# Heavy and row weight chunks alternate, ten raw slots, plain float32 gate and value in a hybrid-block kernel

### What does this kernel compute?

```python
u = rmsnorm(x, norm_g)                                   # x: 1024 x 1024, float32
b_a, c_a, xin_a, z_a, val_b, gate_b, z_b, q_x, z_x, g_a, g_b, g_x = split(u @ w_in)   # 12 x 1024 columns
ya = (silu(z_a) * b_a * causal_dwconv3(c_a * xin_a)) @ w_out_a
yb = causal_dwconv31(val_b * sigmoid(gate_b)) + conv_b_b
yb = (silu(z_b) * silu(layernorm(yb))) @ w_out_b
k, v = split(rmsnorm(mem, mem_norm_g) @ w_kv)            # 256 rows of memory
yx = (silu(z_x) * attention(q_x, k, v)) @ w_out_x        # 4 heads of 256
merged = sigmoid(g_a) * ya + sigmoid(g_b) * yb + sigmoid(g_x) * yx
out = rmsnorm(x + merged @ w_o, final_g)
```

### What was edited?

The order of the chunks is new, with paired and k chunks each followed by a row chunk. There are ten raw slots, each low part is written over its raw chunk, and a slot comes free only when its product is done. Gate and val become whole chunks in plain float32. The first pair works on x times the gain, before the norm, and its products are scaled by the inverse root mean square afterwards. x and mem arrive already turned to channels first; mem is not normed before its products (its scale goes onto the scores and probabilities). The convolution runs in two halves of the channels and starts after the second pair. out_a and out_x are as before: in plain float32 and from the raw slot.

```diff
-RAW_SLOTS = 4
-SPLIT_SLOTS = 4
+RAW_SLOTS = 10
+HI_SLOTS = 4
...
-CHUNK_ORDER = (in_turns("gate", "val") + one_tile("g_a", 0) + one_tile("k", 0) + one_tile("g_a", 1) + one_tile("k", 1)
-               + tiles("v") + in_turns("c_a", "x_a")
-               + tiles("z_a", "b_a", "z_b", "q", "z_x") + in_turns("out_a", "g_x")
+CHUNK_ORDER = ([("gate", 0, 0), ("val", 0, 0)]
+               + [("gate", 0, 1), ("g_a", 0, 0), ("val", 0, 1), ("g_a", 0, 1),
+                  ("gate", 1, 0), ("g_a", 1, 0), ("val", 1, 0), ("g_a", 1, 1),
+                  ("gate", 1, 1), ("z_b", 0, 0), ("val", 1, 1), ("z_b", 0, 1)]
+               + [("k", 0, 0), ("z_b", 1, 0), ("k", 0, 1), ("z_b", 1, 1),
+                  ("k", 1, 0), ("z_a", 0, 0), ("k", 1, 1), ("z_a", 0, 1)]
+               + [("c_a", 0, 0), ("z_a", 1, 0), ("x_a", 0, 0), ("z_a", 1, 1),
+                  ("c_a", 0, 1), ("b_a", 0, 0), ("x_a", 0, 1), ("b_a", 0, 1),
+                  ("c_a", 1, 0), ("b_a", 1, 0), ("x_a", 1, 0), ("b_a", 1, 1),
+                  ("c_a", 1, 1), ("x_a", 1, 1)]
+               + tiles("q", "v", "z_x") + in_turns("out_a", "g_x")
...
-WHOLE = ("c_a", "x_a", "out_a", "out_x")
+WHOLE = ("gate", "val", "c_a", "x_a", "out_a", "out_x")
...
+        raw = sbuf("raw", [P, RAW_SLOTS, CHUNK], at=at)
+        w_lo = sbuf("w_lo", [P, RAW_SLOTS, CHUNK], F32R, at=at)
+        w_hi = sbuf("w_hi", [P, HI_SLOTS, CHUNK], F32R)
...
+            def load(c):
+                if c >= RAW_SLOTS:
+                    sp.wait_ge(chunk_done, c - RAW_SLOTS + 1)
+                sp.dma_start(raw[:, c % RAW_SLOTS, :], weights[c]).then_inc(raw_loaded[c % RAW_SLOTS], 16)
...
+            load_xt(0)
+            sp.dma_start(raw[:, 0, first_half], weights[0][:, first_half]).then_inc(first_half_loaded, 16)
+            load_xt(1)
+            sp.dma_start(raw[:, 0, second_half], weights[0][:, second_half]).then_inc(raw_loaded[0], 16)
+            for c in range(1, 4):
+                load(c)
+            sp.dma_start(param[:], params).then_inc(param_loaded, 16)
+            for c in range(4, 6):
+                load(c)
+            sp.dma_start(mem_cols[:], mem_t).then_inc(mem_cols_loaded, 16)
+            for c in range(6, 9):
+                load(c)
+            sp.dma_start(mem_rows[:], mem).then_inc(mem_rows_loaded, 16)
...
+            def past(c, ahead):
+                round_to(c + ahead)
+                multiply_taps(conv_steps(c)[0])
+                act.wait_ge(chunk_done, c + 1)
...
-                        pe.matmul(into, w_hi[:, slot, cols], u_parts[:, at, :], start=at == 0, stop=False)
...
-                        last = pe.matmul(into, w_lo[:, slot, cols], u_hi[:, at, :], start=False, stop=at == KB - 1)
...
+                rows = xt_gained if j == 0 and kind in ("gate", "val") else u
+                wait_loaded(pe, c)
+                for at in range(KB):
+                    for b in range(PAIR):
+                        cols = slice((at * PAIR + b) * P, (at * PAIR + b + 1) * P)
+                        last = pe.matmul(into[:, b, :], raw[:, c % RAW_SLOTS, cols], rows[:, at, first:WIN],
+                                         start=at == 0 and b == 0, stop=at == KB - 1 and b == PAIR - 1)
```

More of the change, by code:

```diff
@@ L117 @@
 ACT_TAPS = 20
-CONV_FROM = CHUNK_AT["k", 0, 1]
-PER_CHUNK = {"g_a": (6, 1), "k": (8, 4), "v": (9, 6), "c_a": (9, 7), "x_a": (9, 7)}
-PER_CHUNK_LATER = (4, 2)
+CONV_HALVES = 2
+HALF_KB = KB // CONV_HALVES
+ACT_PRODUCTS = ACT_TAPS * HALF_KB
+OWN_TAPS = (TAPS_B - ACT_TAPS) * HALF_KB
+ADDS = ACT_TAPS - 1
+PRODUCT_SLOTS = 4
+CONV_FROM = CHUNK_AT["val", 0, 1]
+CHUNK_STEPS = {"gate": (7, 3), "val": (7, 3), "g_a": (3, 2), "z_b": (3, 2), "k": (9, 5), "c_a": (6, 4), "x_a": (6, 4),
+               "z_a": (3, 2), "b_a": (3, 2), "q": (3, 1), "v": (6, 3)}
 def conv_steps(c):
-    kind, n, h = CHUNK_ORDER[c]
-    steps = [PER_CHUNK[key] for key in ((kind, n, h), (kind, n), kind) if key in PER_CHUNK] + [PER_CHUNK_LATER]
-    return steps[0] if c >= CONV_FROM else (0, 0)
+    return CHUNK_STEPS.get(CHUNK_ORDER[c][0], (0, 0)) if c > CONV_FROM else (0, 0)
 def products_by(c):
     return sum(conv_steps(n)[0] for n in range(c + 1))
-WARM_UP = 19
+WARM_UP = 12
 F32 = mybir.dt.float32
@@ L147, in end_of, with pair_at, build @@
     return CHUNK_AT[(kind, n, 1)]
-def build(nc, x_own, x_halo, mem, weights, params, norm_gains, final_g, out):
+def pair_at(kind, j):
+    return CHUNK_AT[(kind, *HALVES[j])]
+def build(nc, x_t, x_own, mem_t, mem, weights, params, norm_gains, final_g, out):
     from contextlib import ExitStack
@@ L211, in build @@
[L211 to L226, removed]
@@ L272, in build @@
         turn = ctx.enter_context(nc.psum_tensor("turn", [P, 2, COLS], F32))
[L273 to L280, removed]
+        score = main[:, 4:6, :].rearrange("p b (h m) -> p (b h) m", m=MEM)
+        x_mean_square = turn[:, 0, 0:WIN]
+        mem_scale_sum = turn[:, 1, 0:MEM]
+        ln_mean = turn[:, 0:1, 0:TOK]
+        ln_var = main[:, 4, 0:TOK]
+        bank = {("g_a", 0): 4, ("g_a", 1): 5, ("z_b", 0): 4, ("z_b", 1): 5, ("k", 0): 0, ("k", 1): 2,
+                ("z_a", 0): 4, ("z_a", 1): 5, ("b_a", 0): 4, ("b_a", 1): 5, ("q", 0): 4, ("q", 1): 5,
+                ("v", 0): 0, ("v", 1): 2, ("z_x", 0): 0, ("z_x", 1): 1, ("out_a", 0): 2, ("out_a", 1): 3,
+                ("g_x", 0): 0, ("g_x", 1): 1, ("g_b", 0): 4, ("g_b", 1): 5, ("out_x", 0): 0, ("out_x", 1): 1,
+                ("out_b", 0): 2, ("out_b", 1): 3, ("o", 0): 4}
+        pair_banks = {"gate": (0, 2), "val": (1, 3), "c_a": (0, 2), "x_a": (1, 3)}
         def one_bank(kind, n):
@@ L285, in last_quarter, with two_banks @@
         def last_quarter(q):
[L287 to L295, removed]
+            return main[:, (5, 0)[q], 0:QUARTER]
+        def two_banks(kind, n):
+            return main[:, bank[kind, n]:bank[kind, n] + 2, :]
         def pair_bank(kind, j):
-            first = {"c_a": 2, "x_a": 4}[kind]
-            return main[:, first + j % 2, 0:PAIR * WIN_A].rearrange("p (b t) -> p b t", b=PAIR)
+            width = WIN if kind in ("gate", "val") else WIN_A
+            return main[:, pair_banks[kind][j % 2], 0:PAIR * width].rearrange("p (b t) -> p b t", b=PAIR)
         def half(n):
@@ L487, in _ @@
+            for c in range(CHUNKS - 8, CHUNKS):
+                load(c)
             sp.dma_start(final_gain[:], final_g.to_broadcast([P, D])).then_inc(final_loaded, 16)
@@ new lines, in gate_pair, with mem_round @@
+            def gate_pair(j):
+                past(pair_at("gate", j), 5 if j else 1)
+                if j == 0:
+                    act.wait_ge(gate_scaled, 1)
+                if j >= 2:
+                    act.wait_ge(glu_done, j - 1)
+                act.activation(gate[:, j % 2, :, :], pair_bank("gate", j) if j else gate[:, 0, :, :],
+                               ACT.Sigmoid).then_inc(gate_done, 1)
+            def mem_round(blocks_of):
+                act.wait_ge(mem_cols_loaded, 16)
+                for b in blocks_of:
+                    act.activation(mem_hi[:, b, :], mem_cols[:, b, :], ACT.Copy,
+                                   scale=gains[:, KB + b:KB + b + 1]).then_inc(mem_hi_done, 1)
@@ L648, in _ @@
-            for n in range(2):
-                tile_ready("z_b", n)
-                act.activation(silu_z_b[:, half(n)], one_bank("z_b", n), ACT.Silu).then_inc(z_b_done, 1)
+            gate_pair(0)
+            past(pair_at("val", 0), 2)
+            gate_pair(1)
+            row_past("g_a", 0, 0)
+            past(pair_at("val", 1), 5)
+            mem_round(range(KB // 2))
+            row_past("g_a", 0, 1)
+            gate_a_rows(0)
+            gate_pair(2)
+            mem_round(range(KB // 2, KB))
@@ new lines, in _ @@
+            row_past("g_a", 1, 0)
+            past(pair_at("val", 2), 5)
+            mem_square()
+            row_past("g_a", 1, 1)
+            gate_a_rows(1)
+            gate_pair(3)
+            act.wait_ge(mem_squared, MB)
+            act.activation(mem_rootms, mem_sumsq, ACT.Sqrt, scale=1.0 / D, bias=eps[:]).then_inc(mem_root, 1)
+            row_past("z_b", 0, 0)
+            past(pair_at("val", 3), 5)
+            row_past("z_b", 0, 1)
+            swish_z_b(0)
+            row_past("k", 0, 0)
@@ new lines, in _ @@
+            row_past("z_b", 1, 0)
+            row_past("k", 0, 1)
+            round_k(0)
+            row_past("z_b", 1, 1)
+            swish_z_b(1)
+            act.wait_ge(mem_scale_summed, MB)
+            act.activation(mem_scale[:], mem_scale_sum, ACT.Copy).then_inc(mem_scale_done, 1)
+            row_past("k", 1, 0)
+            row_past("z_a", 0, 0)
+            row_past("k", 1, 1)
+            round_k(1)
+            row_past("z_a", 0, 1)
+            swish_z_a(0)
+            copy_c(0)
@@ new lines, in _ @@
+            row_past("z_a", 1, 0)
+            past(pair_at("x_a", 0), 5)
+            row_past("z_a", 1, 1)
+            swish_z_a(1)
+            begin_conv_a(0)
+            copy_c(1)
+            row_past("b_a", 0, 0)
```

(288 more changed lines are left out.)

822 lines of the change are left out of this document (310 added, 512 removed).

### What did one profiled run look like?

How to read it: one execution, slowest core, us unless ns; L and a number is a source line. 1 busy time by engine, 2 the same in 40 slices (tenths; PEclk the granted TensorE clock), 3 DMA queues, 4 the chain that set the end, 5 groups by cost and what they waited for, 6 DMA issues and landing times.

```text
span 294.6 us, 4075 instructions; the slowest of 8 cores (291.4 to 294.6 us)
## 1 busy us (share of the span) xinstructions
PE 277.6 (94%) x1554; PEld 230.9 (78%) x1554; DVE 226.7 (77%) x273; ACT 208.9 (71%) x332; POOL 0.7 (0%) x6
## 2 busy tenths in 40 slices
PE   8999799999999999999889989699999999999992
PEld 8889799898998889999657766586676687547892
DVE  2466879989999999994888897894644775078974
ACT  4659898899998678748887665889634863355553
POOL 0000000000000000000000000000000000000000
PEclk9999799999999999999999999799999999999998
DMA  5999899999867405999999999999986999799901
GB/s 153 326 324 344 275 297 248 265 295 307 276 198 232 143 1 156 265 301 286 304 306 343 320 320 306 326 341 356 317 321 215 308 305 313 260 324 288 315 29 71
DMA packets 11728, 78.66 MB, mean 267 GB/s; under 512 B 1439, under 2 KB 1567, under 8 KB 2621
## 3 DMA queue, kind: packets, MB, share of 16 engines
q1 hardware_dynamic: 11709, 78.41, 83.8%
HBM read 77.88 MB, written 0.52 MB: 266 GB/s over the span
## 4 chain that ended last, share of the span: by engine, by line
PE 60%; DMA 20%; DVE 8%; ACT 7%; issue 3%; SPq 1%; DVEq 0%; ACTq 0%
DMA raw<-weights 20%; PE main L1125 10%; PE main L1083 9%; PE main L1067 9%; PE main L1062 8%; PE main L1061 8%; DVE w_lo L770 6%; ACT w_hi L535 3%; PE main L1139 3%; PE main L1146 3%; PE main L1140 3%; PE main L1108 2%; PE main L1114 1%; PE turn L1153 1%; ACT conv_b L663 1%
## 5 line engine op out<-in xcount | busy, mean ns | idle before, releaser
L770 DVE TENSOR_TENSOR w_lo<-raw,w_hi 128x2048 fp32r<-128x2048 f32 x47 | 106.8, 2286 | 22.4 <-ACT w_hi L535 22.3
L535 ACT ACTIVATE w_hi<-raw 128x2048 fp32r<-128x2048 f32 x47 | 89.9, 1917 | 38.4 <-DMA raw<-weights 38.3
L1061 PE MATMUL main<-w_hi,u_parts 128*128 128x512 f32 x128 | 53.5, 418 | 1.6 <-ACT w_hi L535 1.6
L521 ACT ACTIVATE tap_products<-glu,param 128x128 f32<-128x128 f32 x152 | 46.8, 396 | 8.1 <-DVE conv_b L743 8.0
L1062 PE MATMUL main<-w_hi,u_parts 128*128 128x512 f32 x128 | 51.2, 400 | 0.0
L1067 PE MATMUL main<-w_lo,u_parts 128*128 128x512 f32 x128 | 35.7, 400 | 1.5 <-DVE w_lo L770 1.4
L1061 PEld LDWEIGHTS main<-w_hi,u_parts 128*128 128x128 f32 x128 | 24.6, 192 | 9.1 <-ACT w_hi L535 2.3
L1067 PEld LDWEIGHTS main<-w_lo,u_parts 128*128 128x128 f32 x128 | 23.4, 188 | 9.7 <-DVE w_lo L770 4.7
L1062 PEld LDWEIGHTS main<-w_hi,u_parts 128*128 128x128 f32 x128 | 24.6, 192 | 5.8 <-issue 0.7
L1125 PEld LDWEIGHTS main<-u,raw 128*128 128x128 f32 x256 | 28.8, 191 | 0.1
L1125 PE MATMUL main<-u,raw 128*128 128x130 f32 x256 | 28.8, 275 | 0.0
(11 more groups left out here) (187 smaller groups left out, 380.8 us busy)
## 6 DMA issues: line engine op xcount, KB each, us to landing
raw<-weights SPq DMA_DIRECT2D x61, 1024.0 KB, 8.2
raw_after_a<-weights SPq DMA_DIRECT2D x5, 1024.0 KB, 10.8
raw_after_taps<-weights SPq DMA_DIRECT2D x5, 1024.0 KB, 10.4
raw<-weights SPq DMA_DIRECT2D x2, 512.0 KB, 8.5
mem_rows<-mem SPq DMA_DIRECT2D x2, 512.0 KB, 17.8
x_res<-x_own SPq DMA_DIRECT2D x1, 512.0 KB, 4.7
final_gain<-final_g SPq DMA_DIRECT2D x1, 512.0 KB, 14.6
out<-out_rows SPq DMA_DIRECT2D x2, 256.0 KB, 2.2
```

The costliest lines, as they stand in the source:

```text
L521: act.activation(tap_products[:, tap % 2, c, :], window, ACT.Copy, scale=weight).then_inc(tap_multiplied, 1)
L535: act.activation(w_hi[:, m % SPLIT_SLOTS, :], raw_chunk(n), ACT.Copy).then_inc(hi_done, 1)
L770: dve.tensor_tensor(w_lo[:, m % SPLIT_SLOTS, :], raw_chunk(n), w_hi[:, m % SPLIT_SLOTS, :].bitcast(F32), ALU.subtract).then_inc(lo_done, 1)
L1061: pe.matmul(into, rows_hi[:, at, rows], hi, start=at == 0, stop=False)
```

### What were the times without the change?

| | before |
|---|---|
| time, median of 2 runs | 298.06 us (297.80 to 298.31) |
| the profiled execution's own time | 296.4 us |
| its span on the slowest core (core 3) | 294.6 us |
| PE / PEld busy | 277.6 (94%) / 230.9 (78%) |
| DVE / ACT busy | 226.7 (77%) / 208.9 (71%) |
| DMA | 78.66 MB, mean 267 GB/s |
| mean of one `w_hi` (ACT L535) / `w_lo` (DVE L770) of 128x2048 | 1.917 us x47 / 2.286 us x47 |
| one whole out_a or out_x chunk (PE L1083, 8 records in the chain) | 3.43 us |
| chain of waits | PE 60%, DMA 20%, DVE 8%, ACT 7% |

### What was predicted before the run?

The kernel before was taken as bound in turns, by TensorE on heavy chunks and by weight supply on row chunks. 298 - 9 (start) - 6.5 (later starving) + 1 gave about 283 to 284 us; predicted 284, range 278 to 292.

### Did it help?

New time over old: 1.0101, so slower.

| | before | after |
|---|---|---|
| time, median | 298.12 us (10 runs; 297.94 without one of 311.75) | 300.72 us (11 runs, 300.33 to 302.55) |
| span of the slowest core in the profile | 294.6 us | 299.0 us |
| ratio to before, 95% interval | | 1.0101 [1.0078, 1.0123] |
| PE / DVE / ACT busy, us | 277.6 / 226.7 / 208.9 | 274.3 / 209.0 / 188.4 |
| MB moved, GB/s | 78.66, 267 | 80.24, 268 |

The kernel became 1.0% slower, where 284 us was forecast. VectorE lost 18 us of work and ScalarE 21, and the end did not move with them. In some executions of most of these kernels, the kernel before among them, the granted clock of some cores falls to about 0.81 of full for a long stretch and the time grows by some per cent; their times and spans are left out of the comparisons, so some experiments are told by one execution or by single cores.

A forecast was written before the change was run, and what follows sets the result against it.

The forecast's parts named there:

- the sum had 1: Whole kernel: the forecast's sum, 298 - 9 - 6.5 + 1, adds 1 us, with TensorE's work staying near 262 us.
- That early surplus: Row and heavier chunks alternated behind ten slots: weights arriving early, while DMA engines idled before, should feed the late rows.
- The 2.80 us of a row chunk: Kernel before: TensorE's time for a row chunk, read at 98.29 to 101.09 us, against 3.25 us for 1 MB.
- some 17 us: Kernel before: time put to the start, as eight pairs are 33 us of work and end at 52.66 us.
- 52.66 less 33: Kernel before: the eight gate and val pairs end at 52.66 us and are 33 us of work.
- 8 us of start, a gain of 9: Start: TensorE begins on x not yet normed at about 7 us; start estimated at 8 us, gaining 9.
- I expect 5 to remain: From 52.66 us to the end: some 12 us lost to starving shrink to 5, a gain of 6 to 7.
- mostly off the path: ScalarE and VectorE lose eight splits each, 1.9 and 2.3 us apiece, said to lie mostly off the path.
- The rival named in the prediction: Slots wait for TensorE, ScalarE rounds five chunks ahead, VectorE falls behind; about 296 us; within 2% had chance 0.14.

### Why was the prediction wrong?

**The main cause.** The changed order saves waiting for weights, as forecast, but it stacks the 31-tap convolution onto the splits of the row chunks, in two queues that are worked in order; what TensorE no longer waits for from the DMA engines, it waits for from VectorE and ScalarE. With VectorE's first taps moved later, and with the convolution's additions on VectorE and its products on ScalarE cut to 4 of 128 columns, the changed kernel took 288.0 us, and 300.7 us without these edits. The cost is in two parts that cover each other: a stall of TensorE at 51 us, behind a tap that waits, and the load of the convolution after it. With the taps moved alone nothing was won (303.0 us in one execution); with small additions alone the time was 296.5 us; with both it was 292.8 us in one execution; with small products too, 288.0, which still holds the longer last stage told of below. How much of the last 4.8 us would be had by placing the convolution elsewhere, with all its work kept, was not tried. The same cuts were not made in the kernel before either; that the convolution costs little there is read from its trace alone, where TensorE is busy at full clock for all of 52.5 to 137.4 us.

**Where it goes, on the slowest cores.** TensorE's first product on weights starts at 8.9 us instead of 12.2 (3.3 less), but at half the clock (2.2 more). Its work at full pace is 3 us more. What waits and a lower clock cost among the gate and val chunks, the new stall apart, shrinks from 5.5 to 1.1 us. The new stall at 51 us costs 8.7 us and the half clock after it 2.9. In the late row chunks the kernel before lost 12.2 us (70.2 us from 137.4 to 207.6, for 58 us of work); the kernel after loses 5.3 at the q chunks, with its clock at half for part of it. The last stage is 2.2 us longer. The sum is 3.3 less, 2.2 and 3.0 more, 4.4 less, 11.6 more, 6.9 less and 2.2 more: 4.4 us, and TensorE's end moved from 289.2 to 293.4 us.

**The steps that held.** TensorE's work was put at about 262 us at full pace, and it is 262: the sum of its chunks, with the waits and the half clock taken out. Against the kernel before that is 3 us more, though, and the sum had 1. The gate and val chunks were put at 4.35 us each in plain float32, scaled from the c_a chunks by columns; they take 4.19 to 4.30 us, or 0.26 to 0.27 us for each of the 16 products with 158 columns. The Trainium skill, "FP8 and Floating Point Precision", section TensorE Precision Notes, says that true FP32 makes 4 passes through the array. Four passes of 158 columns at 2.4 GHz would be 0.263 us, an estimate from that page, and this trace agrees. That early surplus would feed the late rows held too: the kernel after waits for no row chunk's landing after 60 us.

**Two readings behind the forecast.** The 2.80 us of a row chunk were read at 98.29 to 101.09 us, which is one half of a v chunk (a v chunk works on two blocks of memory rows); it has the same twelve products of 512 columns as a row chunk, and in the changed kernel a row chunk does take 2.80 us (108.95 to 111.75). The "some 17 us" of start do not follow from 52.66 less 33, which is 19.7; 2.1 us of turning mem are in between, and the trace has 12.2 us to the first product and 5.5 us of waits and lower clock, which is 17.7. So both values stand, the one by the likeness of the two chunks.

**The step that failed: "8 us of start, a gain of 9".** The forecast let the start cost 8 us, where the kernel before lost some 17. At the end of the gate and val stage (14 chunks, 77.7 us) TensorE had done 54 us of work, so it had lost 24 us and not 8. Some 12 of these are the start itself: the first product at 8.9 us and not at 7, the half clock under it and small waits. The other 11.6 are the stall at 51 us and the half clock after it. The estimate looked at when weights land and what TensorE does with them, and did not follow the queues between. The row chunk (g_a) that TensorE stood for had landed, and its high part was made 2 us before TensorE needed the low part. VectorE was idle, held for 12.8 us by a tap of the convolution, whose input stood in ScalarE's queue behind the rounding of a chunk that landed only at 52.9 us. The Trainium skill, "TensorE: Matmul & The Clock Gate", section Architectural detail, says that ScalarE and VectorE take their queues strictly in order; the row with 12.79 us of idle time in front of a tap, with a `w_lo` behind it that was ready to run, agrees. The change wrote ScalarE's rounding five chunks ahead, and so tied ScalarE's small outputs to the landing of far later chunks.

**The step that failed: "I expect 5 to remain".** From the end of the gate and val stage on, 12 us of starving for weights were to shrink to 5. The number came out, by luck: 5.3 us are lost at the q chunks. But TensorE stands there for the splits and the convolution and not for weights, and the loss is that small only because the stall at 51 us had given VectorE and ScalarE a lead. With the taps moved later the stall was gone and the time did not fall; on one core TensorE then stood 7.5 us for low parts in eight waits, and 3.8 us at q instead of 2.8. The work taken from ScalarE and VectorE was called mostly off the path, and their load was then only a rival. What counts is their load by stage. In the kernel before, from 86 to 138 us, the taps ran beside v, c_a and x_a chunks, which ask TensorE for 5.6 and 3.6 us each and, for c_a and x_a, nothing of the splits. VectorE was busy there as well, but it kept up, and TensorE never stood:

```profile
86.50:109.00 22.50, 22.50 (x100) 18.13 (x99) 21.67 (x42) 16.90 (x48) 0.00 (x0) 1.00 0.44 141
109.00:137.40 28.40, 28.40 (x258) 28.40 (x256) 24.27 (x56) 20.29 (x59) 0.00 (x0) 1.00 0.82 238
```

These are stretches of the kernel before; the columns are busy time of PE, PEld, DVE, ACT and POOL, then clock, DMA share and GB/s. In the kernel after, most c_a and x_a chunks come with a row chunk to be split, and v comes only after the convolution. While the convolution runs, VectorE makes 12 low parts (27 us) in the kernel before, from 60.1 to 149.0 us, and 19 (43 us) in the kernel after, from 51.0 to 163.6 us. The same columns there:

```profile
78.00:111.70 33.70, 33.70 (x243) 31.58 (x242) 30.51 (x46) 31.76 (x64) 0.00 (x0) 1.00 0.84 280
111.70:163.60 51.90, 51.90 (x361) 47.53 (x361) 48.80 (x91) 42.04 (x98) 0.00 (x0) 1.00 0.99 324
163.60:175.00 11.40, 8.05 (x29) 5.87 (x28) 11.20 (x16) 6.58 (x6) 0.00 (x0) 0.85 0.81 269
```

TensorE shows no idle time in the first two, as the stall before had given the other two engines a lead. In the third the lead is used up. Making gate and val whole took work from VectorE and ScalarE where they then stood idle (13.4 and 13.8 us busy in the 42.1 us from 8.9 to 51.0), as the convolution can't start before the second pair.

**What the forecast put at nothing.** The change lets ScalarE wait for the last out_b chunk before it rounds the first half of merged, the input of the last product. That is on the path to the end: with this wait taken away the last stage took 14.9 us instead of 17.1.

**The rival named in the prediction** came nearer: it had ScalarE rounding five chunks ahead before its outputs, VectorE falling behind with splits and taps where k and row chunks alternate, and about 296 us. The two causes are those that the runs show. But the large stall came earlier than it said, before the k chunks, with VectorE idle in its queue and not behind with work, and it was 5 us too low; the half clock after the stall (2.9 us) and the last stage (2.2 us) were not in it.

### What carries over to other kernels?

When weights are made to arrive earlier, follow one chunk through every in-order queue between the landing and the product, and ask of each instruction ahead of it what the farthest thing is that it waits for. Sum the helper engines' load by stage and not over the span: work taken from an engine where it then stands idle wins nothing, and alternating heavy and light chunks for TensorE may pile the light chunks' splits onto other work. A stall taken away may win nothing by itself, when it was also the time in which another engine caught up; test the two together before either is given up.

### What did the runs show of the hardware?

TensorE's clock fell to its lower level (0.50, which is 1.2 of 2.4 GHz) with short holes: with 3.4 us idle between the 12 warm-up products and the first weights, the next 4.4 us ran at 0.50; with 19 warm-up products the hole was 0.9 us and the clock 1.00. Whether the shorter hole or the longer warm-up kept it up was not tried apart. The low clock cost 2.2 us after the hole of 3.4 us (a half chunk in 4.38 us instead of 2.15) and 2.9 us after the stall of 8.7 us at 51 us (a gate chunk in 6.16 us instead of 4.19, four products in 1.87 instead of 0.93).

In the changed kernel the weights came to core 1 at 344 to 350 GB/s from 8.9 to 78 us, with the DMA share between 0.98 and 1.01, whether TensorE worked or stood.
